# Layer 1's output projection: packed hi/lo fp32r products in place of plain f32 ones

**Profile.** How to read it: one execution, slowest core, us unless ns; L and a number is a source line. 1 busy time by engine, 2 the same in 40 slices (tenths; PEclk the granted TensorE clock), 3 DMA queues, 4 the chain that set the end, 5 groups by cost and what they waited for, 6 DMA issues and landing times.

```text
span 997.6 us, 15503 instructions; the slowest of 8 cores (990.2 to 997.6 us)
## 1 busy us (share of the span) xinstructions
PE 949.4 (95%) x6594; PEld 905.1 (91%) x6594; DVE 507.9 (51%) x796; ACT 416.8 (42%) x738; POOL 55.3 (6%) x76
## 2 busy tenths in 40 slices
PE   4968999999999999999999999999999998999996
PEld 3767778999899999999999999999967888999996
DVE  4286777329363321233333233457674316888863
ACT  5654456434332222222221122325444456776661
POOL 0000000110000000000000000020024212000001
PEclk9979999999999999999999999999899999999998
DMA  8921004530322222222222222236311225777781
GB/s 264 323 100 58 16 14 130 183 101 27 119 80 71 83 85 85 81 71 82 85 85 82 69 82 64 83 92 207 101 61 52 77 106 149 250 237 244 219 247 37
DMA packets 33575, 114.77 MB, mean 115 GB/s; under 512 B 3851, under 2 KB 5771, under 8 KB 33035
## 3 DMA queue, kind: packets, MB, share of 16 engines
q1 hardware_dynamic: 32211, 111.32, 36.1%
q10 hardware_dynamic: 1296, 2.47, 0.9%
HBM read 113.05 MB, written 0.72 MB: 114 GB/s over the span
## 4 chain that ended last, share of the span: by engine, by line
PE 85%; DVE 5%; ACT 4%; DMA 2%; SPq 2%; issue 1%; POOL 1%; POOLq 0%; DVEq 0%; ACTq 0%
PE PP L552 56%; PE PP L605 10%; PE PP L606 4%; PE PP L590 4%; DMA MR<-in_mem 2%; PE PP L721 1%; SPq L1856 1%; PE PP L750 1%; PE PP L965 1%; PE PP L966 1%; PE PP L967 1%; PE PP L736 1%; SPq L1850 1%; PE PP L692 1%; DVE WL L1367 1%
## 5 line engine op out<-in xcount | busy, mean ns | idle before, releaser
L1367 DVE TENSOR_TENSOR WL<-WR,WH 128x1024 fp32r<-128x1024 f32 (+2 forms) x178 | 210.6, 1190 | 173.0 <-ACT WH L1018 172.4
L552 PE MATMUL PP<-HH,WH 128*128 128x296 f32 (+1 forms) x880 | 200.4, 305 | 3.1 <-DVE GT L1674 2.4
L1018 ACT ACTIVATE WH<-WR 128x1024 fp32r<-128x1024 f32 (+2 forms) x178 | 179.3, 1012 | 51.4 <-DMA WR<-in_w 51.1
L552 PE MATMUL PP<-HH,WL 128*128 128x296 f32 (+1 forms) x880 | 199.2, 303 | 0.0
L552 PE MATMUL PP<-HL,WH 128*128 128x296 f32 (+1 forms) x880 | 199.0, 303 | 0.0
L552 PEld LDWEIGHTS PP<-HH,WH 128*128 128x128 f32 x880 | 145.4, 190 | 5.1 <-DVE WL L1367 2.7
L552 PEld LDWEIGHTS PP<-HL,WH 128*128 128x128 f32 x880 | 145.6, 190 | 0.5
L552 PEld LDWEIGHTS PP<-HH,WL 128*128 128x128 f32 x880 | 145.0, 190 | 0.4
L605 PE MATMUL PP<-H,WH 128*128 128x352 f32 x352 | 98.2, 359 | 2.1 <-DVE H L1355 2.1
L606 PE MATMUL PP<-H,WL 128*128 128x176 f32 x352 | 86.7, 246 | 0.0
L552 PE MATMUL PP<-IL,WH 128*128 128x296 f32 x352 | 76.7, 299 | 0.0
(11 more groups left out here) (198 smaller groups left out, 1396.3 us busy)
## 6 DMA issues: line engine op xcount, KB each, us to landing
WR<-in_w SPq DMA_DIRECT2D x172, 512.0 KB, 3.9
WR<-in_w SPq DMA_DIRECT2D x16, 384.0 KB, 3.2
XS<-in_x SPq DMA_DIRECT2D x8, 512.0 KB, 11.8
XT<-in_x_tok SPq DMA_DIRECT2D x8, 512.0 KB, 19.6
X<-in_slots ACTq DMA_DIRECT2D x8, 296.0 KB, 8.1
MR<-in_mem SPq DMA_DIRECT2D x2, 1024.0 KB, 15.4
WR<-in_w SPq DMA_DIRECT2D x6, 192.0 KB, 2.4
MT<-in_mem_tok SPq DMA_DIRECT2D x1, 1024.0 KB, 25.4
```

The source lines that it names most:

```text
L552: ins = MM(o, w, r, start=first and n < len(outs), stop=last and n >= 2 * len(outs))
L1018: return A(dst, src, ACT.Copy, scale=scale)
L1367: V.tensor_tensor(lo[:, 0:w], raw[:, 0:w], as_f32(hi[:, 0:w]), ALU.subtract).then_inc(w_lo_dve, 1)
```

**Starting point.**

| what | us |
|---|---|
| median of 3 runs | 997.83 (997.0 to 998.42) |
| profiled execution | 999.39 |
| its longest core's span (cores 990.2 to 997.6) | 997.6 |
| TensorE busy, of the span | 949.4 (95%) |
| VectorE / ScalarE / GpSimd busy | 507.9 / 416.8 / 55.3 |
| layer 1's output products, from 817.40 | 19.36 |
| window 764 to 808: TensorE / VectorE / ScalarE busy of 44.0 | 43.63 / 17.32 / 23.92 |
| window 870 to 940: TensorE / VectorE / ScalarE busy of 70.0 | 70.00 / 59.42 / 49.20 |

**Computes.**

```python
def reference(x, mem, positions, norm_gains, ...):
    for l in range(DEPTH):                      # DEPTH = 2
        h = rms_norm(x, norm_gains[l, 0])
        z = h @ w_in[l]
        z_main, z_mem = z[..., :MAIN_W], z[..., MAIN_W:]     # 768 and 256
        if l < N_A_LAYERS:
            y_main = pool_mixer(z_main, w_pool[l], pool_scale[l])
        else:
            y_main = dilated_mixer(z_main, positions, shared)
        y_mem = memory_attn(z_mem, mem, mem_norm[l], w_mem_kv[l])
        y = jnp.concatenate([y_main, y_mem], axis=-1) @ w_out[l]   # the product that changes
        x = x + rms_norm(y, norm_gains[l, 1])
        h = rms_norm(x, norm_gains[l, 2])
        gu = h @ w_gate_up[l]
        y = (jax.nn.silu(gu[..., :D_FF]) * gu[..., D_FF:]) @ w_down[l]
        x = x + rms_norm(y, norm_gains[l, 3])
        ...
```

**Patch.** The output jobs of layer 1 are no longer plain. Their weights are split as all others are. `C2` holds the attention output as a high half, written by ScalarE where it wrote `C1`, and a low half, which VectorE subtracts from PSUM behind it (new `pv` and `mem_pv` stages on VectorE; TensorE waits for them before it uses the banks again). Each output tile comes in two parts side by side in its bank: ScalarE copies the second to `LT`, VectorE adds it to the first and writes `Y1`, and ScalarE then squares `Y1`.

```diff
-PLAIN = [o.l == 1 and o.kind in ("q", "out") for o in JOBS]
+PLAIN = [o.l == 1 and o.kind == "q" for o in JOBS]
...
-        C1 = at("C1", [P, KT, NQ], F32, o_y + 4 * KT * NQ)
+        C2 = at("C2", [P, KT, 2, NQ], F32R, o_y + 4 * KT * NQ)
...
                 if n:
                     pe.wait_ge(m_out, n)
+                if l and u:
+                    pe.wait_ge(m_low, u)
...
-                    pe.wait_ge(m_out, sum(len(q) for q in MEM_Q))
+                    pe.wait_ge(m_low, len(MEM_Q[1]))
...
-                plain([j], [outs(j)], C1, OUT_ORDER[1], mixed if m == 0 else None)
+                packed([j], [outs2(j)], C2, OUT_ORDER[1], mixed if m == 0 else None)
...
-                copy(C1[r, j // 2:j // 2 + 5:2, QT * t:QT * (t + 1)],
-                     bank(PV_BANK[u % 3])[r, 0:3 * QT].rearrange("p (g q) -> p g q", g=3)).then_inc(c1_done, 1)
+                copy(C2[r, j // 2:j // 2 + 5:2, 0, QT * t:QT * (t + 1)],
+                     bank(PV_BANK[u % 3])[r, 0:3 * QT].rearrange("p (g q) -> p g q", g=3)).then_inc(c1_high, 1)
...
                 if (o.kind, o.l) == ("out", 1):
                     act.wait_ge(mm_done, j + 1)
-                    ps = bank(o.banks[0])[:, 0:NQ]
-                    square(o.i, ps, sq1, ss1, y_sq, y_ss, 2 * NADD)
-                    copy(Y1[:, o.i, :], ps).then_inc(read_by["a"], 1)
+                    if o.i >= 2:
+                        act.wait_ge(*reader_of(J["out", 1, o.i - 2]))
+                    copy(LT[o.i % 2][:, 0, :], bank(o.banks[0])[:, NQ:2 * NQ]).then_inc(lo_kept, 1)
+                    act.wait_ge(*reader_of(j))
+                    square(o.i, Y1[:, o.i, :], sq1, ss1, y_sq, y_ss, 2 * NADD)
...
             def mem_pv(l, u):
-                if l == 0 and u == len(MEM_Q[0]) - 1:
+                if l:
+                    n, a, w = mem_units(1)[u]
+                    dve.wait_ge(m_out, n + 1)
+                    for t in range(2):
+                        ins = V.tensor_tensor(C2[:, NMT + t, 1, a:a + w], mem_out(1, t, w),
+                                              as_f32(C2[:, NMT + t, 0, a:a + w]), ALU.subtract)
+                    ins.then_inc(m_low, 1)
+                elif u == len(MEM_Q[0]) - 1:
...
+            def pv(_l, u):
+                j, t = UNITS[u]
+                r = slice(DH * (j % 2), DH * (j % 2 + 1))
+                cols = slice(QT * t, QT * (t + 1))
+                dve.wait_ge(c1_high, u + 1)
+                V.tensor_tensor(C2[r, j // 2:j // 2 + 5:2, 1, cols],
+                                bank(PV_BANK[u % 3])[r, 0:3 * QT].rearrange("p (g q) -> p g q", g=3),
+                                as_f32(C2[r, j // 2:j // 2 + 5:2, 0, cols]), ALU.subtract).then_inc(c1_done, 1)
...
                     if n == NMT - 1:
+                        mem_pv(1, 1)
                         rope(n)
+                if (o.kind, o.l) == ("out", 1):
+                    dve.wait_ge(mm_done, j + 1)
+                    dve.wait_ge(lo_kept, o.i + 1)
+                    V.tensor_tensor(Y1[:, o.i, :], bank(o.banks[0])[:, 0:NQ], LT[o.i % 2][:, 0, :], ALU.add) \
+                        .then_inc(read_by["d"], 1)
```

More of the change, by code:

```diff
@@ L157, in plan_jobs @@
     for m in range(KT):
-        add("out", 1, m, KT, single(4), "a")
+        add("out", 1, m, KT, single(4), "d")
     turn[0] = 0
@@ L443, in build @@
             "scored", "masked", "max_done", "exp_done", "log_done", "lse_done", "weight_done", "coef_done", "prob_done"))
-        tr_done, pt_done, pv_done, c1_done = (sem(n) for n in ("tr_done", "pt_done", "pv_done", "c1_done"))
+        tr_done, pt_done, pv_done, c1_high, c1_done, m_low = (sem(n) for n in (
+            "tr_done", "pt_done", "pv_done", "c1_high", "c1_done", "m_low"))
         out_done = sem("out_done")
@@ L1131, in mem_pv @@
                 for t in range(2):
-                    ins = copy((C1[:, NMT + t, a:a + w] if l else MO[:, t, a:a + w]), mem_out(l, t, w))
+                    ins = copy((C2[:, NMT + t, 0, a:a + w] if l else MO[:, t, a:a + w]), mem_out(l, t, w))
                 ins.then_inc(m_out, 1)
@@ L1301, in _ @@
                     act.wait_ge(mm_done, j + 1)
-                    if o.i >= 2:
-                        act.wait_ge(*reader_of(J["up", 1, o.i - 2]))
+                    act.wait_ge(*reader_of(J["up", 1, o.i - 2] if o.i >= 2 else J["out", 1, KT - 2 + o.i]))
                     copy(LT[o.i % 2][:, :, :], PP[o.banks[0] // 2][:, :, NQ:2 * NQ]).then_inc(lo_kept, 1)
@@ L1553, in score @@
                                        op0=ALU.mult, op1=ALU.mult).then_inc(coef_done, 1)
-            STAGE = {"mem_pv": mem_pv, "score": score}
+            def pv(_l, u):
[6 more added lines that the diff above has]
+                                as_f32(C2[r, j // 2:j // 2 + 5:2, 0, cols]), ALU.subtract).then_inc(c1_done, 1)
+            STAGE = {"mem_pv": mem_pv, "score": score, "pv": pv}
             KEYS_LATE = [J["k", 1, ROPE_ORDER[n]] for n in (1, 2)]
@@ L1731, in _ @@
                         dve.wait_ge(rows_copied, 5)
-                    dve.wait_ge(lo_kept, o.i + 1)
+                    dve.wait_ge(lo_kept, KT + o.i + 1)
                     V.tensor_tensor(gu[:, :, :], PP[o.banks[0] // 2][:, :, 0:NQ], LT[o.i % 2][:, :, :], ALU.add) \
@@ L1747, in _ @@
                     dve.wait_ge(mm_done, j + 1)
-                    dve.wait_ge(lo_kept, NF + m + 1)
+                    dve.wait_ge(lo_kept, KT + NF + m + 1)
                     V.tensor_tensor(Y1[:, m, :], ps[:, 0:NQ], LT[m % 2][:, 0, :], ALU.add).then_inc(read_by["d"], 1)
@@ L1755, in _ @@
                 for name, l, u in SLOTS.get(j, ()) if j not in POOL_ROUND else ():
-                    if name in STAGE:
+                    if name in STAGE and (name, l, u) != ("mem_pv", 1, 1):
                         STAGE[name](l, u)
```

**Estimate beforehand.** VectorE and ScalarE, working in program order, were expected to hold the output stage to 3.1 us a tile against TensorE's 2.2. 6.7 + 1.5 + 1.4 + 2.5 + 0.4 = 12.5 us, less 1.5, gave 1008.8 us, range 1003.0 to 1013.5.

**Outcome.** New time over old: 1.0127, so slower.

The changed kernel took 1012.06 us (median of 4 runs, 1011.43 to 1024.66) against 997.41 us of the kernel before: the ratio is 1.0127, with a 95% interval from 1.0075 to 1.018, so it is slower. Medians are over all runs, ratios over the fast ones (in the others the cores of one die ran for longer at a lower clock). The profiled execution took 1011.43 us; its longest core is core 6, with a span of 1009.2 us.

The account below looks back on a forecast made before the run.

Parts of the forecast that it names:

- TensorE's gain: Output stage: 64 packed products take 17.4 us against 19.4 for plain ones, about 1.9 us won if VectorE and ScalarE keep up.
- The output stage: Splits and tile reading in program order take 3.1 us a tile against TensorE's 2.2: 6.7 us lost, TensorE's 1.9 included.
- The burst: Start of the output stage: three of four splits run together before the second tile is read, put at 10.0 us.
- The clock behind it: Behind the output stage: TensorE idles some 9 us longer, so its granted clock falls; 1.5 us added.
- Value slots: Attention: four value-job slots each get a weight split, so the masking comes 0.65 us later four times: 2.5 us.
- First value unit: Attention: it frees its bank only after the subtract too, 0.4 us lost.
- The memory unit: Memory attention: VectorE's low half comes only behind the rotation, while TensorE's next transposes wait for it: 1.4 us lost.
- The discount of 1.5 us: Taken off the summed losses over the whole kernel, since some delays may hide in each other's waits.
- The faster alternative: Splits lie in waits in attention and output stage; only a 0.7 us longer last read opposes TensorE's 1.9: 996.6 us, chance 0.05.

**Why the prediction was right, and which of its terms missed.**

The main cause of the slowdown (997.4 to 1012.1 us, ratio 1.0127, interval 1.0075 to 1.018) is the order of two engines' programs in the output stage. For every output tile ScalarE first made a high half of later weights (1.04 us), VectorE then the low half (1.22), and only behind it VectorE's add of the tile (0.33), for which ScalarE's square waited. The stage, from the first output product to the first feed-forward product, grew from 23.4 to 30.2 us, though TensorE's own part shrank from 19.4 to 18.0. With the tile read ahead of the splits, and not one instruction less, it took 22.6 us, and the kernel 1006.57 (ratio 1.0082). The Trainium skill (Perfetto Trace Analysis, section Tensor Engine Instruction) calls the queues of ScalarE, VectorE and GpSimd strict first-in-first-out; VectorE's rows agree: the add stands behind the 1.22 us low half although both of its inputs were there. The rest of the slowdown lies in the attention units ahead of that stage, in low halves and weight splits that VectorE makes on their chain, and in stretches where TensorE's granted clock was at its lower level.

- **Direction and size.** Slower by over 0.2% was forecast with a chance of 0.90, at 1008.8 us within 1003.0 to 1013.5. Measured: 1012.06.
- **TensorE's gain.** 1.9 us were priced in for packed products of 0.272 us against plain ones of 0.302. The trace has 18.0 us for the 64 packed products and 19.4 for the plain ones: 1.4 us. Of the missing 0.5, 0.3 are two longer distances near the end of the products; with the tile read first they are gone, and the products take 17.7 us.
- **The output stage.** The prediction put the second tile's square at 10.0 us after the start of the stage, behind a burst of splits, each of five further tiles at 3.1 us and the last square at 26.4 (its own terms add up to 26.5). The burst was right to about 0.1 us; measured were 2.84 us a tile, and the last square ended at 25.4, 5.7 us later than before. So this term, forecast at 6.7, was 1 us too high; the instructions overlap a little at their handovers, where the prediction had added something for each.
- **The clock behind it.** 1.5 us were added because TensorE would stand idle some 9 us longer behind its last product and its clock would fall. It stood idle 7.1 us, and the granted clock was 0.50 (1.2 GHz) already in the norm's small products and for about 5 us of the feed-forward stage. From the last square to the first feed-forward product it took 4.8 us instead of 3.7, and the feed-forward stage 0.8 more: together 1.9, so that stage and clock together were forecast at 8.2 us and measured at 7.6. Only the norm's 1.1 us went with the idle time. The feed-forward stage took 98.9 us, as before, in a kernel with the same 7.1 us of idle time (the changed one with VectorE's additions in attention moved), and 100.1 in one without them (plain products, but all the splits): it went with how long the clock stayed low past its first product (3.5 us for 98.9, 5.3 for 99.7, 6.2 for 100.1). That this term came out near its size is therefore in part luck.
- **Value slots.** In each of the four attention units between the value jobs the masking was to come 0.65 us later, behind a weight split: 2.5 us in all. Measured were 2.1 (31.6 against 29.5 us from the 4th to the 8th masking). With the low halves of the weights moved into the gap behind the masking, where VectorE waits for ScalarE, the stretch went back to 29.5 on every core, which shows that their place is the cause. The forecast mechanism was only part of what happened. The masking did wait for the low half in the first of the four slots (0.6 us); in the three others, on 7 of 8 cores (on core 3 the clock fell there), it began 0.03 to 0.05 us behind the scores, as before, and the scores were late because TensorE had stood 0.5 us waiting for GpSimd, whose last scaling took 1.60 us beside the low half and 0.56 without it. The prediction had no such term. The low half ended within 0.1 us of the scores there, and the move removes both, so the size that came out is in part luck.
- **First value unit.** It frees its PSUM bank only behind VectorE's subtraction. 0.4 us were forecast for that, and the stretch from the 8th masking to the first output product took 0.5 longer (15.2 against 14.7).
- **The memory unit, the term that was mis-sized.** VectorE makes the low half of the memory attention's first result only behind the rotation of the keys, and TensorE's next transposes wait for it. 1.4 us were forecast for that wait, and the wait was right: 2.0 us idle instead of 0.56 on every core, 1.5 more. What the prediction left out is that this idle time can also let the clock fall. On cores 2, 4 and 6 of the changed kernel the clock fell 4 to 5 us before the first masking, and the stretch from the queries to it was 66.3 to 66.7 us; on four others it fell 1 to 2 us before it and on core 3 not at all, and they had 63.3 to 64.1, against 61.8 to 63.2 before. On core 6 the six scores behind the wait took 4.25 us instead of 2.22. The slowest core, which sets the time, was one of the three: up to its first masking it needed 3.5 us more than the slowest core before, not 1.4.
- **The discount of 1.5 us.** The prediction took it off because some delays might hide in each other's waits. The runs show no such hiding: each move gave back its own loss in its own stretch, and with both the kernel came to 1001.58 us (ratio 1.0045, 0.9997 to 1.0093), where adding up the two gains in ratio gives 1.0037. That the terms sum to 12.5 us and the stretches behind the first query product, medians of the cores, to 12.8 is nevertheless partly luck: the output stage and the value slots were forecast 1.4 us too high, and 1.2 us were not forecast: 0.4 up to the 2nd masking, where TensorE waits for the memory attention's second low half (1.05 us idle instead of 0.74, on the core whose clock stayed up), and 0.8 up to the 4th, where the clock fell on more cores than before. From the slowest core before to the slowest after those stretches grew by 14.3 us (316.0 to 330.3).
- **The faster alternative.** It was that the splits fall into waits and only a longer last read stands against TensorE's gain, at 996.6 us. With the tiles read first and VectorE's additions in attention moved that is nearly the structure, and the output stage then won 0.5 us (23.4 to 22.9), but the attention's low halves were still on the chain, and no gain in time was measured.

That the amount of work was not the cause is shown by a kernel with plain products but all the splits: its output stage took 23.4 us as before, and two runs of it took 1002.4 and 1002.8 us where the kernel before took 999.4. Of these 3 us, 2.1 lie in the value slots and 1.2 in the feed-forward stage.

**What to carry to other kernels.**

When a change gives an engine a new step on the way of a finished tile, look at what stands ahead of that step in the engine's program, not at its busy time: VectorE was busy 52% of the span and still paced the stage. Work that runs ahead for later jobs belongs behind the reading of the present tile, or into a gap in which the engine waits for a partner. A product that gets 10% faster in a stage of 19 us can win 2 us at most (here 1.4), so each microsecond of handover on the chain has to be counted first.

**What the runs showed of the hardware.**

A TensorE idle time of 2.0 us in a chain with other short gaps was followed, in the same program and the same execution, by a fall of the granted clock to 0.50 within 3 us on 7 of 8 cores, and at different times: on core 6 it was low from about 741 to 751 us, on core 3 it stayed at 1.00 throughout. Where the same idle time was 1.0 us (low half moved forward) or 0.56 (the kernel before), the clock did not fall on any core between it and the first masking. On core 6 the low stretch lasted long after TensorE was busy again: over 6 us of full busy time (744 to about 751).

With plain products and all the splits, where TensorE's gap behind the output stage was that of the kernel before, the clock was low from about 840 to 846.7 us on core 6, and in the kernel before from about 842 to 845.3; the feed-forward stage took 100.1 against 98.9 us. So the same gap has a price that differs by 1 to 3 us between cores and executions, and a comparison of single stretches has to be made with the granted clock beside it. The same holds from core to core: from the 2nd to the 4th masking, cores that kept their clock took 17.2 us and those on which it fell once 18.8, in the kernel before too. The Trainium skill (TensorE: Matmul & The Clock Gate, section Part 1: The HAM clock gate) states that the gate has two levels only and that the place of the switch varies between runs of one kernel; the granted clock of these traces agrees with both.

VectorE's low half of a weight job (1.22 us) lengthens what GpSimd does beside it. The last scaling of a unit in the value slots took 1.59 to 1.60 us in all slots of the three kernels that make a low half there, and 0.55 to 0.56 us in all slots of the three that do not. GpSimd, busy 6% of the span, could in this way hold up TensorE by 0.5 us in a slot. Why the scaling takes longer is not shown by any run.
